# Layer 0's experts joined in layer 1's opening, roots by power, logits in the output stage

## What was changed

1. **Roots by power.** In the output stages, `stage_mlstm` and the six head norms of `stage_odd`, the pair ln and exp on ScalarE is replaced by an addition of eps and a power of -0.5 on GpSimd, and the mean's factor goes into the squares' scale. In `stage_odd` the roots Q, NQ and K stand in GpSimd's order ahead of its parts of the rotations.
2. **Output stage.** Both halves of a tile are multiplied before the tile ahead of it is turned; the gate comes in two loads; the router's weights and biases are loaded here; the logits are multiplied by tiles into a bank of their own as the tiles of hT become ready, copied and turned over at the end of the stage.
3. **Router stage.** It starts with VectorE's bias addition. Six row buffers take the place of three, and the first exponential stands after the third row part.
4. **Combine.** A class `Combine` works by halves of 512 columns: ScalarE weighs, VectorE does the other three steps, the x addition included. The gate comes as two rows (8 KB) and TensorE spreads it to all partitions in four products into PSUM. For layer 0 this runs inside `stage_odd`, one tile ahead of the row scaling; the stage of its own is gone. The eleven small loads are issued by SP behind the combine's. For layer 1 the stage stays, and SP stores x by halves.
5. TensorE starts an input job once that tile's copies are done.

The core of the diff:

```diff
-            sp.dma_start(gate[:, :, :], spread(T.mod_dram[l, :, 2 * D:3 * D])).then_inc(loads.sem, loads.adds(16))
+            for g in range(2):
+                sp.dma_start(gate[:, g, :], spread(T.mod_dram[l, g, 2 * D:3 * D])).then_inc(gate_in[g].sem, gate_in[g].adds(16))
+            with nc.allow_non_contiguous_dma(reason="the router's narrow weights"):
...
+                    sp.dma_start(dst, src).then_inc(router_in.sem, router_in.adds(16))
             T.load_ahead(sp, units[0], units[-1] + 1)
...
             for t in range(NT):
                 act.wait_ge(steps.sem, steps.at(2 * t + 2))
                 act.activation(hT[:, :, t * P:(t + 1) * P], T.x[:, t, :].rearrange("p (c n) -> p c n", c=KC),
-                               ACT.Square, accum_out=stat[:, 0, t:t + 1]).then_inc(squares.sem, squares.adds(1))
-                act.wait_ge(squares.sem, squares.now())
-                act.activation(stat[:, 1, t:t + 1], stat[:, 0, t:t + 1], ACT.Ln, scale=1.0 / D, bias=T.c("eps")).then_inc(
-                    act_steps.sem, act_steps.adds(1))
-                act.wait_ge(act_steps.sem, act_steps.now())
-                act.activation(stat[:, 2, t:t + 1], stat[:, 1, t:t + 1], ACT.Exp, scale=-0.5).then_inc(rstd.sem, rstd.adds(1))
-                modulated.copy_out(act, turns_x, hT, modulated.scalar, 0, 2 * t, 2 * t + 2)
+                               ACT.Square, scale=D ** -0.5, accum_out=stat[:, 0, t:t + 1]).then_inc(squares.sem, squares.adds(1))
+                if t:
+                    modulated.copy_out(act, turns_x, hT, modulated.scalar, 0, 2 * t - 2, 2 * t)
+            modulated.copy_out(act, turns_x, hT, modulated.scalar, 0, 2 * NT - 2)
+            act.wait_ge(logits.sem, logits.at(NT))
+            act.copy(by_expert[:, :], T.ps[0:N_GRP + N_EXP, LOGIT_BANK, 0:TOK]).then_inc(logits_kept.sem, logits_kept.adds(1))
             if states is not None:
                 act.wait_ge(stored.sem, stored.at(32))
...
+        @block.gpsimd
+        def _(pool):
+            for t in range(NT):
+                pool.wait_ge(squares.sem, squares.at(t + 1))
+                nc.gpsimd.tensor_scalar(stat[:, 0, t:t + 1], stat[:, 0, t:t + 1], EPS, None, ALU.add).then_inc(mean.sem, mean.adds(1))
+                pool.wait_ge(mean.sem, mean.now())
+                nc.gpsimd.tensor_tensor(stat[:, 1, t:t + 1], stat[:, 0, t:t + 1], T.c("half")[:, 0:1], ALU.pow).then_inc(
...
             for t in range(NT):
+                if t < 2:
+                    dve.wait_ge(gate_in[t].sem, gate_in[t].at(16))
                 update(t, 0)
+                update(t, 1)
                 if t:
                     modulated.copy_out(dve, turns_x, hT, modulated.vector, 1, 2 * t - 2, 2 * t)
-                update(t, 1)
...
+            def logit(t):
+                for g in (2 * t, 2 * t + 1):
+                    turns_x.wait_copied(pe, g)
+                for c in range(KC):
+                    ins = nc.tensor.matmul(T.ps[0:N_GRP + N_EXP, LOGIT_BANK, t * P:(t + 1) * P], router_w[:, c, :],
+                                           hT[:, c, t * P:(t + 1) * P], start=(c == 0), stop=(c == KC - 1))
+                ins.then_inc(logits.sem, logits.adds(1))
+
             for t in range(NT):
                 multiply(t, 0)
+                multiply(t, 1)
                 if t:
                     turns_x.tensor(pe, 2 * t - 2, 2 * t)
-                multiply(t, 1)
+            pe.wait_ge(router_in.sem, router_in.at(4 * 16))
+            logit(0)
             turns_x.tensor(pe, 2 * NT - 2)
+            for t in range(1, NT):
+                logit(t)
+            pe.wait_ge(logits_kept.sem, logits_kept.at(1))
+            for t in range(NT):
+                nc.tensor.transpose(router.logits_ps[:, t, :], by_expert[:, t * P:(t + 1) * P],
+                                    T.c("ident", N_GRP + N_EXP)[:, 0:N_GRP + N_EXP])
     T.end_stage()
...
-                ins.then_inc(act_steps.sem, act_steps.adds(1))
-                act.wait_ge(act_steps.sem, act_steps.now())
-                act.activation(rstd[:, h, :], ss[:, h, :], ACT.Ln, scale=1.0 / ML_D, bias=T.c("eps")).then_inc(act_steps.sem, act_steps.adds(1))
-                act.wait_ge(act_steps.sem, act_steps.now())
-                act.activation(rstd[:, h, :], rstd[:, h, :], ACT.Exp, scale=-0.5).then_inc(rstd_in.sem, rstd_in.adds(1))
+                                         scale=ML_D ** -0.5, accum_out=ss[:, h, t:t + 1])
+                ins.then_inc(mean_in.sem, mean_in.adds(1))
...
             finish.finish(pool)
+            for h in range(ML_H):
+                pool.wait_ge(mean_in.sem, mean_in.at(h + 1))
+                nc.gpsimd.tensor_scalar(ss[:, h, :], ss[:, h, :], EPS, None, ALU.add).then_inc(mean.sem, mean.adds(1))
...
+    def load(self, sp):
+        T = self.T
+        by_tile = T.y_dram.rearrange("(a k t p) n -> p k t a n", a=2, k=2, p=P)
+        sp.dma_start(self.gate_row, T.mod_dram[self.l, :, 5 * D:6 * D]).then_inc(self.gate_in.sem, self.gate_in.adds(16))
+        for t in range(NT):
+            for a in range(2):
+                fetched = self.fetched[2 * t + a]
+                sp.dma_start(self.rows[t][:, :, a * HALF:(a + 1) * HALF], by_tile[:, :, t, a, :]).then_inc(fetched.sem, fetched.adds(16))
+
+    def spread_gate(self, pe):
+        T = self.T
+        pe.wait_ge(self.gate_in.sem, self.gate_in.at(16))
+        for g in range(2):
+            for n in range(2):
+                ins = T.nc.tensor.matmul(T.ps[:, self.banks[g][n], :], T.c("ident", 2)[:, g:g + 1].broadcast_to([2, P]),
+                                         self.gate_row[:, n * HALF:(n + 1) * HALF], start=True, stop=True)
+        ins.then_inc(self.gate_spread.sem, self.gate_spread.adds(1))
+
+    def weigh(self, act, t):
+        for a in range(2):
+            half, fetched = self.rows[t][:, 0, a * HALF:(a + 1) * HALF], self.fetched[2 * t + a]
+            act.wait_ge(fetched.sem, fetched.at(16))
+            act.mul(half, half, self.T.weights[:, self.l, 0, t:t + 1]).then_inc(self.weighted.sem, self.weighted.adds(1))
+
+    def add(self, dve, t):
+        T, v, steps = self.T, self.T.nc.vector, self.steps
+        for a in range(2):
+            cols = slice(a * HALF, (a + 1) * HALF)
+            first, second = self.rows[t][:, 0, cols], self.rows[t][:, 1, cols]
+            dve.wait_ge(self.weighted.sem, self.weighted.at(2 * t + a + 1))
+            v.scalar_tensor_tensor(out=first, in0=second, scalar=T.weights[:, self.l, 1, t:t + 1], in1=first,
+                                   op0=ALU.mult, op1=ALU.add).then_inc(steps.sem, steps.adds(1))
+            dve.wait_ge(steps.sem, steps.now())
+            if t == 0 and a == 0:
+                dve.wait_ge(self.gate_spread.sem, self.gate_spread.at(1))
+            v.tensor_tensor(first, first, T.ps[:, self.banks[min(t, 1)][a], :], ALU.mult).then_inc(steps.sem, steps.adds(1))
+            dve.wait_ge(steps.sem, steps.now())
+            v.tensor_tensor(T.x[:, t, cols], T.x[:, t, cols], first, ALU.add).then_inc(self.added.sem, self.added.adds(1))
+
...
+            combine.load(sp)
+            for dst, src in ((g_qa, spread(I["mla_q_a_g"][0])), (g_kv, spread(I["mla_kv_a_g"][0])),
...
+                             (flip_near[:, :], I["const"][:, ODD_ONLY:])):
+                sp.dma_start(dst, src).then_inc(loads.sem, loads.adds(16))
...
+            def square_x(t):
+                act.wait_ge(combine.added.sem, combine.added.at(2 * t + 2))
+                act.activation(hT[:, :, t * P:(t + 1) * P], T.x[:, t, :].rearrange("p (c n) -> p c n", c=KC),
+                               ACT.Square, scale=D ** -0.5, accum_out=stat[:, 0, t:t + 1]).then_inc(squares.sem, squares.adds(1))
+
+            combine.weigh(act, 0)
...
+                if t + 1 < NT:
+                    combine.weigh(act, t + 1)
+                square_x(t)
+                if t:
+                    modulated.copy_out(act, turns_x, hT, modulated.scalar, 0, 2 * t - 2, 2 * t)
+            modulated.copy_out(act, turns_x, hT, modulated.scalar, 0, 2 * NT - 2)
...
-            root(QA)
-            root(KV)
...
+            def root(n):
+
+                s = norms[n]
+                pool.wait_ge(sums.sem, sums.at(ORDER.index(n) + 1))
+                g.tensor_scalar(s.stat[:, 0, :], s.stat[:, 0, :], EPS, None, ALU.add).then_inc(mean.sem, mean.adds(1))
+                pool.wait_ge(mean.sem, mean.now())
+                g.tensor_tensor(s.stat[:, 1, :], s.stat[:, 0, :], T.c("half")[:, 0:s.tiles * s.heads], ALU.pow).then_inc(
+                    head_rstd.sem, head_rstd.adds(1))
+
+            root(QA)
+            root(KV)
...
+            for n in (Q, NQ, K):
+                root(n)
...
                                     heads[:, t, :, MLA_NOPE:], cos, ALU.mult).then_inc(straight.sem, straight.adds(1))
+            root(NK)
...
-            for t in range(NT):
-                dve.wait_ge(rstd.sem, rstd.at(2 * t + 2))
+            def row_of(t):
```

(31 more changed lines are left out.)

204 lines of the change are left out of this document (80 added, 124 removed).

## The computation

```
x = x + g1 * (mixer(rmsnorm(x) * (1 + sc1) + sh1) @ w_out)     # output stage
h = rmsnorm(x) * (1 + sc2) + sh2
logits = h @ [w_group (4), w_expert (32)] + bias               # router
y = w0 * expert_a(h) + w1 * expert_b(h)                        # two of 32 experts, FF 512
x = x + g2 * y                                                 # combine
rmsnorm(x) = x * (mean(x*x) + eps) ** -0.5 * gain
```

## The kernel as it stood

| | us |
|---|---|
| median of 2 runs | 1756.19 (1756.04 to 1756.35) |
| the profiled execution | 1756.46 |
| its span, first to last instruction | 1754.7 |
| PE busy in it | 1373.0 (78%) |
| DVE busy | 513.4 (29%) |
| ACT busy | 328.7 (19%) |
| POOL busy | 183.5 (10%) |
| mean granted TensorE clock | 0.922 of full speed |

### One profiled run, no edit

One profiled execution on the slowest core, in us unless ns is written; L12 is line 12 of the kernel. 1 busy time (PEld: TensorE's weight loads), 2 busy tenths in 40 slices (PEclk: granted clock), 3 DMA queues, 4 the chain that ended last, 5 costly groups with the idle time before them and its releaser, 6 DMA issues. The chain is left out here.

```text
span 1754.7 us, 19421 instructions
## 1 busy us (share of the span) xinstructions
PE 1373.0 (78%) x8064; PEld 749.4 (43%) x8064; DVE 513.4 (29%) x975; ACT 328.7 (19%) x748; POOL 183.5 (10%) x195
## 2 busy tenths in 40 slices
PE   5899988655977789877814998996598787988772
PEld 3544444324544445444402446652354444544440
DVE  0152224423222222222203285531332221322222
ACT  1123333430100001000002253422110000100000
POOL 0020010000211111101002001000011111111102
PEclk8899999776999999999966997998699999999996
DMA  9627659544999999999991313005399999999994
GB/s 341 250 79 247 231 167 357 210 179 157 423 423 424 425 425 423 424 423 423 408 363 47 108 66 81 1 25 201 145 424 424 424 424 424 421 424 423 425 403 161
DMA packets 113290, 519.86 MB, mean 296 GB/s; under 512 B 37261, under 2 KB 43085, under 8 KB 88625
## 3 DMA queue, kind: packets, MB, share of 16 engines
q1 hardware_dynamic: 83888, 493.32, 69.5%
q10 hardware_dynamic: 18560, 11.80, 2.3%
q0 software_dynamic: 10752, 13.48, 2.3%
HBM read 516.34 MB, written 23.15 MB: 307 GB/s over the span
## 5 line engine op out<-in xcount | busy, mean ns | idle before, releaser
L2284 PE MATMUL ps<-ring,e_xT 128*64 128x256 f32 x3968 | 476.9, 393 | 99.2 <-DMA ring<-in_moe_w_gate 55.0
L2284 PEld LDWEIGHTS ps<-ring,e_xT 128*64 128x64 f32 x3968 | 291.5, 135 | 304.7 <-issue 104.6
L2298 PE MATMUL ps<-ring,e_hidT 128*64 128x512 f32 x992 | 230.9, 607 | 49.3 <-DMA ring<-in_moe_w_down 48.9
L2298 PEld LDWEIGHTS ps<-ring,e_hidT 128*64 128x64 f32 x992 | 76.5, 139 | 163.4 <-issue 113.4
L2342 POOL DMA_INDIRECT expert_rows<-e_y,table x64 | 65.3, 1020 | 766.1 <-DVE e_y L2457 766.1
L2457 DVE COPY e_y<-ps 128x512 f32<-128x512 f32 x64 | 44.3, 692 | 309.2 <-PE ps L2298 309.2
L2424 ACT ACTIVATE e_sig<-ps 128x256 f32<-128x256 f32 x64 | 24.6, 385 | 536.6 <-PE ps L2284 536.6
L1079 PE MATMUL ps<-ring,hT 128*128 128x512 f32 (+1 forms) x288 | 120.9, 575 | 5.0 <-ACT hT L336 5.0
L2465 DVE RECIPROCAL e_sig<-e_sig 128x256 f32<-128x256 f32 x64 | 112.2, 1753 | 2.2
L2463 DVE TENSOR_SCALAR e_sig<-e_sig 128x256 f32<-128x256 f32 x64 | 18.9, 295 | 300.4 <-ACT e_sig L2424 300.4
L1928 PE MATMUL ps<-ring,hT 128*128 128x512 f32 (+1 forms) x192 | 81.0, 584 | 1.5 <-ACT hT L336 1.5
(11 more groups left out here) (323 smaller groups left out, 1277.1 us busy)
## 6 DMA issues: line engine op xcount, KB each, us to landing
ring<-in_moe_w_gate SPq DMA_DIRECT2D x62, 2048.0 KB, 26.8
ring<-in_moe_w_up SPq DMA_DIRECT2D x62, 2048.0 KB, 26.9
ring<-in_moe_w_down SPq DMA_DIRECT2D x62, 2048.0 KB, 27.0
ring<-in_ada_w SPq DMA_DIRECT2D x24, 2048.0 KB, 12.2
ring<-in_even_w_in SPq DMA_DIRECT2D x5, 2048.0 KB, 18.6
ring<-in_odd_w_in SPq DMA_DIRECT2D x3, 2048.0 KB, 26.8
held<-expert_rows SPq DMA_DIRECT2D x12, 512.0 KB, 9.5
ring<-in_even_w_out SPq DMA_DIRECT2D x2, 2048.0 KB, 12.2
```

What stands on the lines that cost most here:

```text
L2284: ins = nc.tensor.matmul(T.ps[f * BLK:(f + 1) * BLK, bank, 0:FF // 2].rearrange("p (q b) -> p q b", b=2), mine, weights[:, c, f], start=(c ...
L2298: ins = nc.tensor.matmul(T.ps[n * BLK:(n + 1) * BLK, bank, :], mine, weights[:, j, n * HALF:(n + 1) * HALF], start=(j == 0), stop=(j == FC ...
```

## Timing with the edit

New time over old: 0.965, so faster.

The changed kernel took **1694.68 us** (two runs, 1694.3 and 1695.06), against 1756.19 before: ratio 0.965, 95% interval 0.961 to 0.969. That is 61.5 us less where 53.2 were forecast, and inside the range of 1689 to 1721. The profiled execution took 1694.3, its span 1692.5.

What follows compares the result with a forecast made beforehand. Weights were taken to pace the two expert stages, so time cut between them shortens the whole. The terms summed to -53.2 us; 1756.46 less that and 0.3 gave 1703.0 us, range 1689 to 1721.

Steps and rivals of the forecast that it cites:

- What bounds the kernel: Weights set the pace in both expert stages, whose length stays; time cut between them moves the weight stream forward.
- mLSTM roots: mLSTM stage: powers on GpSimd replace ScalarE's roots and their table loads; -6.0 us, bounds -3 and -8.
- Output stage, layer 0: Gate issue to bias addition: tiles follow sooner, logits lie beside other work; -26.2 us, bounds -22 and -28.
- Output stage, layer 1: TensorE's products are the bound, the order hardly matters, the tail shortens; -14.9 us, bounds -11 and -16.
- Router stages: Bias addition to first refill: VectorE's waits for ScalarE's exponentials shrink; -2.8 and -3.7 us, each within 1.
- Hidden, with 14 to spare: Router stages: held load and stores, 7.5 MB, need 19 us of the 33 us before the first refill.
- Combine and opening: Layer 0's combine to layer 1's first input job: starts sooner despite a new gate wait; -10 us, bounds -6 and -13.
- QA and KV: Two of layer 1's six head norms, waited for by few: -0.6 us.
- Head norms: Layer 1's other four, Q, NQ, K and NK: powers on GpSimd hold VectorE's scalings up; +11 us.
- The rival: Layer 1's head norms: powers don't hold VectorE up, +5.5 instead of +11 us, 1697.5 us in all; chance 0.15.
- Last combine: End of layer 1: earlier VectorE work offset by spreading the gate at the low clock; 0, bounds -3 and +2.
- The rival with 16 instead of 26 us in layer 0's output stage: Some other wait ties tile 2 to tile 1 as before, only table loads are gained: 1713 us; chance 0.12.

Runs made afterwards that it cites:

- out_act: The changed kernel with only the output stages' roots back on ScalarE (ln and exp), the new order kept: 1708.5 us.
- out_order: The changed kernel with the old order of TensorE and VectorE in the output stages, roots on GpSimd and logits in the stage kept: 1703.12 us.
- held_late: The changed kernel with the 6 MB held load issued once ScalarE has copied the last row part, instead of at the router stage's start: 1692.68 us.
- rows3: The changed kernel with three row buffers instead of six in the router stage, the first exponential left where the change put it: 1714.52 us.
- gate_by_bank: The changed kernel with the gate's spreading signalled after each of its four products instead of once after the last: 1691.19 us.

## Looking back

### Why the prediction was right, step by step

It was right in the sign, the range and nearly all places; 8.3 us more were gained than forecast. The combine (4.5), the head norms (3.3) and the output stages (2.3 and 1.5) gave more than their terms, the router stages (2.2 and 2.4) less. Both output stages, both router stages and the combine left the bounds of their own terms (28.5 for at most 28, 16.4 for 16, 14.5 for 13; 0.6 and 1.3 for at least 1.8 and 2.7). The total stayed in its range because the range added up all bounds and misses of both signs cancel in part; that much is luck.

- **What bounds the kernel**: held. Both expert stages kept their length within 0.5 us. That the refills began at 392.01, where 392 was forecast, is luck: the output stage gave 2.3 more and the router stage 2.2 less.
- **mLSTM roots**: -6.2 for -6.0. No table load of a root is left. Of the 6.2, 0.8 was there by 239 us (a like row of TensorE, L413 before and L414 after, stands at 239.24 and at 238.48), and 5.4 are from there on: 3.7 behind the last head's denominators, where 3.6 were laid out, and 1.8 ahead of them for 2.4.
- **Output stage, layer 0**: -28.5 for -26.2. The gate issue to the row scaling of tile 2 took 31.6 us, 32.6 were laid out; the rest of the miss is the tail, 6.8 for 8.2. The logits took 1.84 to 1.94 us a tile, 2.2 were taken. That TensorE runs them at the high level was assumed and came true (granted clock 1.00); out_act and out_order show what it is worth.
- **Output stage, layer 1**: -16.4 for -14.9. The last row scaling came 3.1 us earlier after the gate issue, and the tail takes 6.8 instead of 20.1. The recorded addends come to 1212.6 where 1212.9 is written, which changes nothing.
- **Router stages**: -0.6 and -1.3 for -2.8 and -3.7. The failed step is "Hidden, with 14 to spare". The sum of 7.5 MB was right and so was the 33 us window, but the stores do not have that window: the stage ends with their landing, and they share the DMA engines with the 6 MB issued just ahead. The waits for the exponentials did shrink, from 4.64 and 5.56 to 1.34 and 1.32, and the table came earlier; the gathers' start gave it back. I asked whether the bytes fit and not who waits for the last small ones. held_late shows the cause, rows3 how large it could have been. And the small gains that are left are not clear of the scatter between profiles: the nine with this router stage have 34.5 to 35.8 and 34.0 to 36.9 us, the kernel before 35.7 and 36.1.
- **Combine and opening**: -14.5 for -10. The mis-sized term is the landing of the gate row, put at 914.5 "with the last ring unit": against the experts' last store it came 3.7 us earlier, and the products and VectorE's steps came earlier with it. Why it landed so early is not tested. The products took 7.2 us (6.9 forecast) at the granted clock of 0.50 and lay beside the rows' transfer; VectorE, ready for the gate at 881.85, was itself 1.8 us later than forecast, which is why its wait is 0.94 instead of about 6. From VectorE's first use of the gate to the first input job it took 18.1 us, 18.5 forecast. The microsecond for GpSimd's roots meeting VectorE does not show.
- **QA and KV**: -1.4 for -0.6, together with the jobs between.
- **Head norms**: +7.7 for +11, the sign and the place right and the mechanism wrong. I took it that a power holds VectorE up for its whole length. It does not: L1969 took 2.55 beside a power, as before without one. The rival had that part, and its time, 1697.5, is nearer to the measured 1694.68 than the forecast's 1703. But its +5.5 was too low, since the reverse direction was missing from both: GpSimd's addition waits for VectorE's scaling, K's power starts 2 us late, and with it the rotation. VectorE's new waits are 6.34 and 4.67, against 0.28 and 1.92 before, and its multiplications beside the late rotation are 1.0 shorter; that makes 7.8.
- **Last combine**: -0.8 for 0. There the gate at the low clock does cost, 3.25 us of waiting, which gate_by_bank takes away. The recorded addends (1731.2, 2, 6.9 and 10.8) come to 1750.9, not to 1752.1, so by its own parts the term was -0.7.

The Trainium skill's page "SBUF — State Buffer" (Who interferes with whom) has an exclusive lock between a GpSimd instruction that reads SBUF and a VectorE instruction of two SBUF inputs, with the order of issue deciding who waits. For multiplications the rows agree, and so does the addition that waits for VectorE (2.07 and 2.54 for 0.28 us). For a power of 24 to 64 numbers they do not: it waits when it starts under such an instruction (7.67 for 5.61 us), but holds none up while it computes. The measurement decides.

The rival with 16 instead of 26 us in layer 0's output stage is out (28.5). Even out_order, with the old order, keeps 22.0 of them. TensorE did not stay at the low level in the input product: 96 instructions took 42.32 us, 43.43 before.

### What to carry to other kernels

Moving work to an earlier stage can bring transfers together that it kept apart (here 12.3 us between the large load and the first small store became 0.5): look at which small store or gather is waited for, and let the large load go behind it, in parts. In this kernel a power, which costs GpSimd time for each number, paid for one to three numbers in a partition; for 24 and 32 the roots were cheaper on ScalarE, by 7.8 us for four of them. Take each part of a change back alone: the sum shows whether parts depend on each other (27.5 of 28.5 us in layer 0, 21.3 for 16.4 in layer 1). And look at TensorE's granted clock in every variant: of the 9.7 us that the old root cost in layer 0, 2.9 were TensorE's turning and logits at a lower clock behind a wait.
